# Two transformer blocks on one core: split buffers handed over by stage, first weight pieces earlier, embedding woven into the merge, recurrence in three steps

### What is the reference?

```python
def conv_ffn(h, w_up, conv_w, conv_b, w_down):
    u = h @ w_up
    ...
    a, g = jnp.split(acc, 2, axis=-1)
    return (jax.nn.silu(g) * a) @ w_down

def rglru_branch(x_r, y_r, ...):
    ...
    log_a = -LRU_C * r.astype(jnp.float32) * jax.nn.softplus(-lru_lambda.astype(jnp.float32))
    a = jnp.exp(log_a)
    mult = jnp.sqrt(-jnp.expm1(2.0 * log_a))
    mult = jnp.where((jnp.arange(S) == 0)[None, :, None], 1.0, mult)
    b = mult * (i * xc).astype(jnp.float32)
    _, h = lax.associative_scan(combine, (a, b), axis=1)
    y = h.astype(x_r.dtype) * jax.nn.gelu(y_r)
    return y @ w_rnn_o

def second_block(x, p, ...):
    for l in range(DEPTH):
        n = rms_norm(h, attn_norm[l])
        c_q, c_kv, k_r, x_r, y_r, ga, gr = split_columns(n @ w_in[l])
        ...
        h = h + (g_attn * y_attn + g_rnn * y_rnn) @ w_out[l]
        h = h + peer_ffn(rms_norm(h, ffn_norm[l]), w_peer_q[l], peer_subkeys[l], peer_u[l], peer_v[l])
        gate = jax.nn.sigmoid(rms_norm(h, ple_norm[l]) @ w_ple_gate[l])
        h = h + gate * (p[l] @ w_ple_proj[l])
    return rms_norm(h, final_norm)
```

### What was edited?

`place_loads` knows a second mode, set by the step "pace": the buffer that is given back is handed over before the splits are placed, not after, and the low half of the newest piece is held until the next piece's high half or until it is needed. The mode is on in the feed-forward network and from the end of the latent attention on. The marks "early" now place the first loads and splits. The fillers of `weave` are dealt in exact proportion. GELU's and the recurrence's later steps are steps of their own, placed one and two pieces later, the recurrence's for two tiles at a time, and a square stands in for the reciprocal. The embedding is computed between the merges, in buffers that exist already, and the fence after the merges is gone.

```diff
@@ linT
+                elif kind == "yr":
+                    later(1, lambda: step("yr2", L))
+                    later(2, lambda: step("yr3", L))
@@ weave
-        rounds = len(jobs) + lag + 1
+        rounds, total = len(jobs) + lag + 1, sum(f[1] for f in todo)
...
-            advance(n, -(-left // (rounds - n)), False)
+            advance(n, left - total * (rounds - 1 - n) // rounds, False)
@@ feed-forward network; after the latent attention
     fence()
+    step("pace", 1)
@@ end of the feed-forward network
+    step("pace", 0)
     step("fence", "block2")
@@ recurrent
+        pair.append((j, sr.ap))
+        if j % 2 == 0 or j == 15:
+            later(1, lambda two=tuple(pair): step("rec2", two, a2, square_free))
+            later(2, lambda two=tuple(pair): step("rec3", two))
+            pair.clear()
@@ merge and embedding
-    for c in range(16):
-        s = PT.next()
-        step("merge", c, s.ap, list(s.free), xt[c])
...
-    n6 = scale(N6)["keys"]
-    fence()
-    st.close()
...
+    emb, fin = tiles(work[:, 0:4096]), tiles(acc.rearrange("p i c -> p (i c)"))
+    GB = CB
     for c in range(4):
         p = piece(D["w_ple_proj"][c])
         step("take", p)
         for j in range(4):
             s = PP.next()
-            step("embed", c, j, p, s.ap, list(s.free))
+            step("embed", c, j, p, s.ap, list(s.free), [("gm", 127)])
             s.free = [("emb", 4 * c + j)]
         step("give", p)
-        tick()
+        for k in range(4 * c, 4 * c + 4):
+            s = PT.next()
+            step("merge", k, s.ap, list(s.free), xt[k])
+            xt[k] = ("merge", k)
+            s.free = [xt[k]]
+            if k:
+                prepare(N6, k - 1, xt[k - 1])
+    prepare(N6, 15, xt[15])
+    n6 = scale(N6)["keys"]
@@ place_loads
+        def lows(left, need=-1):
+            while held and (len(held) > left or held[0] <= need):
+                p = pieces[held[0]]
+                raw_free[p["raw"]], raw_busy[p["raw"]] = ("lo", held[0]), False
+                made.append(("lo", held.pop(0)))
...
             if s[0] == "take":
                 if n["split"] <= n["take"]:
                     pump()
                 n["take"] += 1
+                lows(most, s[1])
+            elif s[0] == "early":
+                while n["load"] <= s[1]:
+                    load()
+                while n["split"] <= s[2]:
+                    split()
             elif s[0] == "give":
-                pump()
+                if not most:
+                    pump()
                 p = pieces[s[1]]
...
+                if most:
+                    pump()
+            elif s[0] == "pace":
+                most = s[1]
@@ vector_program, recurrence (line 2011 on)
-                e.tensor_scalar(z, w, 1.0, None, ALU.add).then_inc(*V.up())
-                e.reciprocal(z, z).then_inc(*V.up())
-                e.scalar_tensor_tensor(out=w, in0=w, scalar=0.5, in1=z, op0=ALU.mult, op1=ALU.mult
-                                       ).then_inc(*V.up(("rec_w", j)))
...
+                for j, (_, r, w, _) in two:
+                    e.scalar_tensor_tensor(out=a2, in0=r, scalar=0.25, in1=r, op0=ALU.mult, op1=ALU.mult).then_inc(*V.up())
+                    e.scalar_tensor_tensor(out=w, in0=a2, scalar=0.25, in1=w, op0=ALU.add, op1=ALU.mult
+                                           ).then_inc(*V.up(("rec_w", j)))
```

More of the change, by code:

```diff
@@ L757, in program @@
     step("lambda")
-    yt = [None] * 16
+    yt, pair = [None] * 16, []
+    square = SQ.next()
+    square_free = list(square.free)
+    a2, square.free = square.ap, [("rec_w", 15)]
     def recurrent(j):
@@ L831, in program @@
     weave(jobs, mla_front, mla_back, todo, 2)
+    flush()
     fence()
+    step("pace", 1)
     st2.close()
@@ L1056, in program @@
             s = PP.next()
-            step("embed", c, j, p, s.ap, list(s.free))
+            step("embed", c, j, p, s.ap, list(s.free), [("gm", 127)])
             s.free = [("emb", 4 * c + j)]
         step("give", p)
-        tick()
-    flush()
-    N7 = prenorm("final_norm_2", XT, 16, None)
+        for k in range(4 * c, 4 * c + 4):
[7 more added lines that the diff above has]
+    n6 = scale(N6)["keys"]
+    N7 = prenorm("final_norm_2", XT, 16, None, [("tr", 15)])
     N7["dst"] = fin
@@ L1089, in place_loads, with load, split @@
         n = {"load": 0, "split": 0, "cut": 0, "take": 0}
+        held, most = [], 0
+        def lows(left, need=-1):
[3 more added lines that the diff above has]
+                made.append(("lo", held.pop(0)))
+        def load():
+            a, p = n["load"] % NRAW, pieces[n["load"]]
+            p["raw"], p["raw_free"] = a, raw_free[a]
+            raw_busy[a] = True
+            made.append(("load", n["load"]))
+            n["load"] += 1
+        def split():
+            b, p = n["cut"] % NSPL, pieces[n["split"]]
+            n["cut"] += 1
+            p["spl"], p["spl_free"] = b, spl_free[b]
+            spl_busy[b] = True
+            made.append(("hi", n["split"]))
+            held.append(n["split"])
+            n["split"] += 1
+            lows(most)
         def pump():
@@ L1094, in pump @@
                 moved = False
[L1095 to L1103, removed]
+                if n["load"] < len(pieces) and not raw_busy[n["load"] % NRAW]:
+                    load()
+                    moved = True
                 if n["split"] < n["load"]:
-                    p = pieces[n["split"]]
-                    if not p["cut"]:
+                    if not pieces[n["split"]]["cut"]:
                         n["split"] += 1
@@ L1384, in tensor_program @@
             elif k == "embed":
-                _, c, j, p, ap, before = s
+                _, c, j, p, ap, before, kept = s
                 a = spl_ap[pieces[p]["spl"]]
@@ L1481, in evac @@
                 e.activation(Y[:, n, :], L["u"], ACT.Square).then_inc(*A.up(("yr", n)))
-                q.wait_ge(*done(("yr2", n)))
-                e.activation(Y[:, n, :], Y[:, n, :], ACT.Tanh, scale=0.7978845608028654).then_inc(*A.up(("yr3", n)))
             elif kind == "sig":
@@ L1496, in scalar_program @@
             k = s[0]
-            if k == "split":
+            if k == "hi":
                 p = pieces[s[1]]
@@ L1603, in scalar_program @@
                              ).then_inc(*A.up(("rec_a", j)))
-                q.wait_ge(*done(("rec_w", j)))
-                e.activation(w, w, ACT.Sqrt).then_inc(*A.up(("rec_s", j)))
+            elif k == "rec2":
+                for j, (_, _, w, _) in s[1]:
+                    q.wait_ge(*done(("rec_w", j)))
+                    e.activation(w, w, ACT.Sqrt).then_inc(*A.up(("rec_s", j)))
+            elif k == "yr2":
+                y, n = Y[:, s[1]["n"], :], s[1]["n"]
+                q.wait_ge(*done(("yr2", n)))
+                e.activation(y, y, ACT.Tanh, scale=0.7978845608028654).then_inc(*A.up(("yr3", n)))
             elif k == "mla_o" and s[4] == "A":
@@ L1634, in scalar_program @@
             elif k == "embed":
-                _, c, j, p, ap, before = s
+                _, c, j, p, ap, before, kept = s
                 q.wait_ge(*done(("used", p) if j == 3 else ("emb_mm", 4 * c + j)))
+                for x in kept:
+                    q.wait_ge(*done(x))
                 e.activation(emb[:, 4 * c + j, :], ap[:, 0:S], ACT.Copy).then_inc(*A.up(("emb", 4 * c + j)))
@@ L1702, in evac @@
                 e.tensor_tensor(L["u"], o, N["R"], ALU.mult).then_inc(*V.up(("sc", L["id"], 0)))
[L1703 to L1711, removed]
             elif kind == "copy":
@@ L1774, in vector_program @@
             k = s[0]
-            if k == "split":
+            if k == "lo":
                 p = pieces[s[1]]
@@ L2009, in vector_program @@
                                        ).then_inc(*V.up(("rec_g", j)))
-                q.wait_ge(*done(("rec_t", j)))
-                e.tensor_scalar(z, w, 1.0, None, ALU.add).then_inc(*V.up())
-                q.wait_ge(*V.now())
-                e.reciprocal(z, z).then_inc(*V.up())
-                q.wait_ge(*V.now())
-                e.scalar_tensor_tensor(out=w, in0=w, scalar=0.5, in1=z, op0=ALU.mult, op1=ALU.mult
-                                       ).then_inc(*V.up(("rec_w", j)))
-                q.wait_ge(*done(("rec_s", j)))
@@ L2018, in vector_program @@
[L2018 to L2026, removed]
+            elif k == "yr2":
+                L = s[1]
+                y, n = Y[:, L["n"], :], L["n"]
+                q.wait_ge(*done(("yr", n)))
+                e.tensor_scalar(y, y, 0.044715, 1.0, ALU.mult, ALU.add).then_inc(*V.up())
+                q.wait_ge(*V.now())
+                e.tensor_tensor(y, y, L["u"], ALU.mult).then_inc(*V.up(("yr2", n)))
+            elif k == "yr3":
+                L = s[1]
+                y, n = Y[:, L["n"], :], L["n"]
+                q.wait_ge(*done(("yr3", n)))
+                e.scalar_tensor_tensor(out=y, in0=y, scalar=1.0, in1=L["u"], op0=ALU.add, op1=ALU.mult
```

(24 more changed lines are left out.)

### Where does the old version spend its time?

One profiled execution on the slowest core, in us unless ns is written; L12 is line 12 of the kernel. 1 busy time (PEld: TensorE's weight loads), 2 busy tenths in 40 slices (PEclk: granted clock), 3 DMA queues, 4 the chain that ended last, 5 costly groups with the idle time before them and its releaser, 6 DMA issues.

```text
span 4109.4 us, 67003 instructions
## 1 busy us (share of the span) xinstructions
PE 3919.6 (95%) x28202; PEld 3656.7 (89%) x28202; DVE 2530.1 (62%) x4344; ACT 1877.7 (46%) x2731; POOL 610.8 (15%) x474
## 2 busy tenths in 40 slices
PE   7999999999999988988999999999999999999998
PEld 6886889999999988887999999999999888888878
DVE  4454466666666677777555567777554455555555
ACT  4333345444444545555444444555444344444454
POOL 1000001000000210000000028888700000000011
PEclk9997999999999999999999999999999999999999
DMA  5432346666665554343656668888876677777744
GB/s 172 161 119 77 92 129 200 204 210 197 206 199 169 160 157 139 122 134 118 188 185 185 186 185 192 205 201 206 219 225 203 198 233 239 229 238 231 237 146 139
DMA packets 266349, 743.47 MB, mean 181 GB/s; under 512 B 60413, under 2 KB 87453, under 8 KB 265918
## 3 DMA queue, kind: packets, MB, share of 16 engines
q1 hardware_dynamic: 215358, 688.69, 53.9%
q0 software_dynamic: 50688, 50.49, 5.9%
HBM read 703.23 MB, written 35.83 MB: 180 GB/s over the span
## 4 chain that ended last, share of the span: by engine, by line
PE 76%; DVE 14%; ACT 6%; issue 2%; POOL 1%; DMA 1%; SPq 0%; DVEq 0%; ACTq 0%; POOLq 0%
PE ps L1223 52%; PE ps L1407 17%; DVE spl L1780 6%; ACT sph L1502 4%; PE ps L1232 2%; DVE t L1791 2%; PE ps L1332 1%; PE ps L1360 1%; DVE t L1702 1%; DVE t L2013 1%; PE ps L1342 1%; POOL total L2133 1%; DVE t L1973 0%; ACT t L1581 0%; DVE t L1932 0%
## 5 line engine op out<-in xcount | busy, mean ns | idle before, releaser
L1223 PE MATMUL ps<-hcat,sph 128*128 128x256 f32 x11840 | 2179.9, 286 | 68.2 <-DVE spl L1780 40.6
L1780 DVE TENSOR_TENSOR spl<-raw,sph 128x1024 fp32r<-128x1024 f32 (+2 forms) x1292 | 1543.5, 1196 | 993.3 <-ACT sph L1502 992.0
L1223 PEld LDWEIGHTS ps<-hcat,sph 128*128 128x128 f32 x11840 | 1867.3, 194 | 94.5 <-DVE spl L1780 48.8
L1223 PE MATMUL ps<-hcat,spl 128*128 128x256 f32 x5920 | 1686.1, 285 | 0.0
L1502 ACT ACTIVATE sph<-raw 128x1024 fp32r<-128x1024 f32 (+2 forms) x1292 | 1315.5, 1026 | 783.9 <-PE ps L1223 536.2
L1223 PEld LDWEIGHTS ps<-hcat,spl 128*128 128x128 f32 x5920 | 1147.7, 194 | 0.0
L1223 PE MATMUL ps<-t,sph 128*128 128x256 f32 x3488 | 633.4, 284 | 32.1 <-DVE spl L1780 15.0
L1407 PE MATMUL ps<-sph,t 128*128 128x512 f32 x2048 | 646.1, 397 | 9.6 <-DVE t L2098 9.6
L1223 PEld LDWEIGHTS ps<-t,sph 128*128 128x128 f32 x3488 | 542.2, 191 | 39.8 <-DVE spl L1780 19.8
L1223 PE MATMUL ps<-t,spl 128*128 128x256 f32 x1744 | 493.3, 283 | 0.0
L1407 PEld LDWEIGHTS ps<-sph,t 128*128 128x128 f32 x2048 | 386.0, 188 | 103.3 <-DVE t L2098 9.8
(11 more groups left out here) (245 smaller groups left out, 2335.9 us busy)
## 6 DMA issues: line engine op xcount, KB each, us to landing
raw<-in_u_dense SPq DMA_DIRECT2D x256, 512.0 KB, 4.5
raw<-in_peer_v SPq DMA_DIRECT2D x256, 512.0 KB, 4.5
raw<-in_w_up SPq DMA_DIRECT2D x176, 512.0 KB, 4.4
raw<-in_w_down SPq DMA_DIRECT2D x80, 512.0 KB, 4.4
raw<-in_w_in SPq DMA_DIRECT2D x52, 512.0 KB, 4.4
gates_scratch<-t POOLq DMA_DIRECT2D x32, 512.0 KB, 3.0
raw<-in_w_xr SPq DMA_DIRECT2D x32, 512.0 KB, 3.9
raw<-in_w_yr SPq DMA_DIRECT2D x32, 512.0 KB, 3.8
```

The source lines that it names most:

```text
L1223: ins = e.matmul(o, lhsT=a[c][:, j * 128:(j + 1) * 128], rhs=L["x"][d][:, n, :], start=k0 + j + c + d == 0, stop=k0 + j == last and c == 1)
L1780: e.tensor_tensor(l[:, 0:p["n"]], raw_ap[p["raw"]][:, 0:p["n"]], h[:, 0:p["n"]].bitcast(fp32), ALU.subtract).then_inc(*V.up(("lo", s[1])))
```

### How fast was the old version?

| what | value |
|---|---|
| time, median of 3 runs | 4110.88 us (4106.86 to 4115.78) |
| the profiled execution's own time | 4111.25 us |
| its span in the profile | 4109.4 us |
| TensorE matmul busy | 3919.6 us (95%) |
| VectorE busy | 2530.1 us (62%) |
| ScalarE busy | 1877.7 us (46%) |
| mean granted TensorE clock | 0.975 of full |

### What was predicted before the run?

TensorE was taken to bound the kernel, with only its standstill to be won. Terms of minus 9, 12, 14 and 9 us sum to minus 44, cut to minus 40 for other waits: 4071 us, range 4040 to 4100 us.

### What happened to the run time?

The edit saved 1.5% of the run time.

The changed kernel takes 4048.72 us (median of 4 runs, 4047.91 to 4052.55) beside 4109.77 us of the kernel before in the same series; the ratio is 0.9851, with a 95% interval from 0.9834 to 0.9868. That is 61 us less, where 40 us were forecast (4071 us). The time lies inside the forecast range; but three of the four terms of the sum were far off, in both directions.

The account below looks back on a forecast made before the run.

Parts of the forecast that it names:

- Handing the buffer over one piece earlier takes the high half off VectorE's path: Feed-forward network: a third to a half of TensorE's 29.5 us of short waits for the low half goes, minus 12 us.
- The recurrence in three steps: Recurrence: two thirds of TensorE's 13.3 and 8.2 us waits go, with the reciprocals' 28.0 us off VectorE, minus 14 us.
- The early first pieces: Kernel start: early splits let TensorE start near 17 us instead of 26.02 us, bounded by loads of x, minus 9 us.
- The woven embedding: Kernel end: the embedding's 96 multiplications move into the first of two 20 us windows and shorten the second, minus 9 us.
- The rival, a high half ahead of the evacuation in ScalarE's queue: Feed-forward: evacuations delayed 1.03 us, 0.2 us per piece costs TensorE 52 us, about 4123 us; slower by over 0.2%: 0.06.

### Why was the prediction right in the sum and wrong in its terms?

The main cause of the outcome is that in the feed-forward network the low half of a weight piece is held back until the next piece's high half has been placed. Before, ScalarE and VectorE took turns: the next high half came only behind the low half and the evacuation of the one before, and TensorE waited for the low half. With the old order put back there alone, the kernel took 4089.6 us instead of 4048.7 us, so this is worth 41 of the 61 us; the stretch itself took 810.7 instead of 771.2 us, and TensorE's wait for low halves in it was 25.1 instead of 0.4 us. The second cause is the dealing of fillers between the attention jobs: with the old rounding alone it took 4067.3 us, so it is worth 19 us. If the two add, they leave 1 us for everything else.

- **"Handing the buffer over one piece earlier takes the high half off VectorE's path", 12 us.** The gain was in the right place, but the mechanism named was wrong and the size three times too small. With the buffer handed over earlier and nothing held, the feed-forward network took 809.3 us, as before (810.4 us). With the hold and without the earlier hand-over it took 772.1 us, as in the changed kernel (771.2 us). The size was a third to a half of TensorE's short waits for the low half, 29.5 us in all and 25.4 us of them in that stretch. But these waits were all won, and 13 us more: the same matmuls were booked 754.1 instead of 767.4 us busy, at a granted clock of 1.00 instead of 0.99. The better sign was two engines waiting for each other: VectorE 209.8 us for ScalarE's high halves, ScalarE 192.4 us for VectorE's evacuations, with 3.18 us for a turn of the ring.
- **The dealing of fillers** had no term in the sum. The page before showed it: the fourth of the 40 slices has a granted clock of 0.7, and in 350 to 370 us it was 0.50 with next to no DMA. I read "TensorE busy" as work, although it held only some 30 matmuls in each 10 us.
- **The recurrence in three steps, 14 us.** It was worth nothing: with the old recurrence put back the kernel took 4048.7 us, the same. The step that failed is that shorter work on VectorE shortens what TensorE waits for. VectorE was 23 us less busy with the new recurrence (275.4 against 298.2 us, over 402 us), and its wait for ScalarE's high halves rose from 29.8 to 68.4 us. The two waits of TensorE that the term was to shorten, 13.3 and 8.2 us before, were 13.1 and 7.2 us after. Once the low halves were held in this stretch too (and the buffers handed over as before), the kernel took 4004.8 us; how much the new recurrence has in that is open, since the hold was not run with the old one.
- **The early first pieces, 9 us.** TensorE started at 11.15 us instead of 26.02 us, even earlier than the 17 us I had put, but the first load of w_cmp, the weight that follows, came 1.7 us later. The sum counted the first matmul and not the supply behind it: two pieces were split early, and the splits that follow were delayed from 23.50 to 28.44 us, since ScalarE ran the early ones ahead of the norm's squares. TensorE stood still for 8.67 us and then had a granted clock of 0.60 from 30 to 40 us. This is read from the traces; no run put it back alone.
- **The woven embedding, 9 us.** The end, from the first load of the embedding's weights, became 6.5 us shorter, near the forecast. But with nothing held it took 154.9 us, as before (154.5 us), with the embedding woven all the same: the gain needs the hold, and I had given it to the weaving. No run has the hold without the weaving, so the share of the weaving is open.
- **The rival, a high half ahead of the evacuation in ScalarE's queue.** It was told as a way to 4123 us, with some 260 pieces in the feed-forward network (there are 272). The earlier hand-over does cost time: with the hold and without it the kernel took 4036.4 us, 12 us less. But none of that lies in the feed-forward network, where I had looked for it. That the place in ScalarE's queue is the reason was not shown.

The sum came out near the truth by luck: a term that was missing (19 us) and one that was sized too small (29 us more) stood against two terms that gave nothing (23 us), and the start, the latents and the end were together some 8 us short.

### What carries over to other kernels?

Where two engines that work through fixed lists make the two halves of one thing, try not to place the second half directly behind the first. Let the second engine do the half of the piece before, so that its input is ready when it comes to it. Here that was worth 39 us in one stage and 33 us in another, while freeing 23 us of work on one of the engines was worth nothing by itself. Look for the pair of waits in opposite directions, and for stretches where the bottleneck reads busy at half clock with few instructions. An early start was worth nothing here, since the supply behind it did not come early too.

### What did the runs show that I had not expected?

- A stretch whose TensorE reads 10 us busy in 10 us held about half of the matmuls (30 and 31 against 66 and 52) at a granted clock of 0.50. Spreading the same fillers evenly held the clock at 1.00 there and won some 18 us.
- The list of waits is not the whole price of waiting: TensorE's waits for the low half in the feed-forward network fell by 25 us, and the stretch by 39 us. The listed waits match TensorE's idle time, before and after; the rest had been booked as busy, 767.4 against 754.1 us for the same matmuls.
- Of the two waits of the ring, either can stay. In the changed kernel VectorE still waits 120.8 us for high halves, and with the hold alone ScalarE still waits 166.7 us for evacuations; the stretch takes 771 to 772 us in both.
- The Trainium skill (Trainium Architecture — The Big Picture, Inside one NeuronCore) says that each engine has its own instruction stream and meets the others only through semaphores. The trace agrees: in the ring of 3.18 us for one turn each engine waits for the other's last operation and goes on when it has ended.
